# Splitting the overflow phases of a mixture-of-experts stage and guarding their token loads

## The edit

Each overflow phase becomes two half phases of two tiles; a tile now holds the same half (of the contraction for gate and up, of the output columns for down) of two visits' weights. In the list of steps the half phases stand between fixed phases one by one, and some lifts stand elsewhere. A split gate or up keeps its PSUM bank from the first half to the second. ScalarE reads the number of visits, and the load of an overflow round's token rows has the condition that the round has a visit.

```diff
-    ("up", 1), ("lift", 3), ("turn", 1), ("gate", 8), ("down", 1),
-    ("gate", 2), ("up", 8), ("up", 2), ("lift", 9), ("turn", 2), ("turn", 8), ("gate", 3), ("down", 2), ("down", 8),
-    ("up", 3), ("lift", 4), ("turn", 3), ("gate", 9), ("down", 3),
...
-    ("gate", 6), ("up", 6), ("lift", 7), ("up", 10), ("turn", 6), ("turn", 10), ("gate", 7), ("down", 6), ("down", 10),
+    ("up", 1), ("gate", 8, 0), ("turn", 1), ("gate", 2), ("gate", 8, 1), ("lift", 3), ("down", 1), ("up", 8, 0),
+    ("up", 2), ("up", 8, 1), ("turn", 2), ("gate", 3), ("turn", 8), ("down", 8, 0), ("lift", 9), ("down", 2), ("down", 8, 1), ("lift", 4),
...
+    ("up", 6), ("up", 10, 1), ("turn", 6), ("gate", 7), ("turn", 10), ("down", 10, 0), ("down", 6), ("down", 10, 1),
     ("up", 7), ("spread", 0), ("turn", 7), ("down", 7))
...
+            for i, (n, w, part) in enumerate(PHASES):
+                for j in range(2):
+                    spill = (layer[0], n - BASE, w, part, 2 * j) if n >= BASE else None
...
+                places = [(t, half_n) for t in ts] if p < BASE else [(t, n) for t in ts for n in range(2)]
+                n = P // len(places)
...
+                if part != 1:
+                    pe_open(pe, u)
+                for h in range(2) if part is None else (part,):
...
+                if part != 0:
+                    ins.then_inc(work_full, 1)
...
+            act.wait_ge(visits_ready, st.layer + 1)
+            visits = act.value_load(visit_tile[0:1, SPILL:SPILL + 1], min_val=0, max_val=SPILL)
...
+                if n < BASE:
+                    act.dma_start(waiting(n), rows).then_inc(tokens_in[i % 2], 16)
+                else:
+                    act.dma_start(waiting(n), rows, cond=visits > 4 * (n - BASE)).then_inc(tokens_in[i % 2], 16)
...
+                    if w == 2:
+                        units = down_units(moes[layer], n)
+                        sp.wait_ge(work_full, units[half_n if part is None else part] + 1)
+                    elif part == 0 or (part is None and half_n == 0):
+                        sp.wait_ge(half_used, 2 * ROUNDS * layer + sum(o < 2 and q != 1 for _, o, q in PHASES[0:i]) + 1)
...
+                    layer, quad, w, part, j = at.spill
+                    j += half_n
+                    src = stream[bass.ds(firsts[j] + (2 * w + moe_tile[layer]), 1), :, part * TILE // 2:part * TILE // 2 + TILE // 2]
                     sp.dma_start(slot_of(at.slot, lo, TILE // 2), src.rearrange("a p n -> p (a n)"),
-                                 cond=visits > 4 * quad + j % 4).then_inc(to[at.slot], 16)
+                                 cond=visits > 4 * quad + j).then_inc(to[at.slot], 16)
```

More of the change, by code:

```diff
@@ L54 @@
 DOUBLES = (ROUNDS + 1) // 2
-MOE_TILES = 3 * (NEXP + SPILL)
 EARLY = 4
@@ L58 @@
     ("gate", 0), ("up", 0), ("lift", 8), ("lift", 2), ("turn", 0), ("gate", 1), ("down", 0),
-    ("up", 1), ("lift", 3), ("turn", 1), ("gate", 8), ("down", 1),
-    ("gate", 2), ("up", 8), ("up", 2), ("lift", 9), ("turn", 2), ("turn", 8), ("gate", 3), ("down", 2), ("down", 8),
-    ("up", 3), ("lift", 4), ("turn", 3), ("gate", 9), ("down", 3),
-    ("gate", 4), ("up", 9), ("up", 4), ("lift", 5), ("turn", 4), ("turn", 9), ("gate", 5), ("down", 4), ("down", 9),
-    ("lift", 10), ("up", 5), ("lift", 6), ("turn", 5), ("gate", 10), ("down", 5),
@@ L64 @@
-    ("gate", 6), ("up", 6), ("lift", 7), ("up", 10), ("turn", 6), ("turn", 10), ("gate", 7), ("down", 6), ("down", 10),
+    ("up", 1), ("gate", 8, 0), ("turn", 1), ("gate", 2), ("gate", 8, 1), ("lift", 3), ("down", 1), ("up", 8, 0),
+    ("up", 2), ("up", 8, 1), ("turn", 2), ("gate", 3), ("turn", 8), ("down", 8, 0), ("lift", 9), ("down", 2), ("down", 8, 1), ("lift", 4),
+    ("up", 3), ("gate", 9, 0), ("turn", 3), ("gate", 4), ("gate", 9, 1), ("lift", 5), ("down", 3), ("up", 9, 0),
+    ("up", 4), ("up", 9, 1), ("turn", 4), ("gate", 5), ("turn", 9), ("down", 9, 0), ("lift", 10), ("down", 4), ("down", 9, 1), ("lift", 6),
@@ L65 @@
+    ("up", 5), ("gate", 10, 0), ("turn", 5), ("gate", 6), ("gate", 10, 1), ("lift", 7), ("down", 5), ("up", 10, 0),
+    ("up", 6), ("up", 10, 1), ("turn", 6), ("gate", 7), ("turn", 10), ("down", 10, 0), ("down", 6), ("down", 10, 1),
     ("up", 7), ("spread", 0), ("turn", 7), ("down", 7))
 UNITS = {"gate": 1, "up": 1, "lift": 2, "turn": 1, "spread": 1, "down": 2}
-PHASES = [(n, ("gate", "up", "down").index(kind)) for kind, n in STEPS if kind in ("gate", "up", "down")]
-ORDER = [n for kind, n in STEPS if kind == "up"]
@@ L69, with units_taken @@
-DOWNS = [n for kind, n in STEPS if kind == "down"]
-LIFTS = [n for kind, n in STEPS if kind == "lift"]
-GATES = [n for kind, n in STEPS if kind == "gate"]
+def units_taken(kind, n, part=None):
+    if part is None:
+        return UNITS[kind]
+    return 1 if kind == "down" or part == 1 else 0
+PHASES = [(step[1], ("gate", "up", "down").index(step[0]), step[2] if len(step) > 2 else None)
+          for step in STEPS if step[0] in ("gate", "up", "down")]
+ORDER = [n for n, w, part in PHASES if w == 1 and part != 0]
@@ L72 @@
+DOWNS = [n for n, w, part in PHASES if w == 2 and part != 1]
+LIFTS = [step[1] for step in STEPS if step[0] == "lift"]
+GATES = [n for n, w, part in PHASES if w == 0 and part != 1]
 assert GATES == [0, 1] + LIFTS
@@ L191, in schedule @@
         add("norm2", i, unit=1, sq=8, h=1, rstd=1)
-        add("moe", i, unit=11 + sum(UNITS[kind] for kind, _ in STEPS), tile=MOE_TILES, acc=1)
+        add("moe", i, unit=11 + sum(units_taken(*step) for step in STEPS), tile=2 * len(PHASES), acc=1)
         add("residual", i, x=1)
@@ L197, in schedule @@
         after.source = st
-    assert n["tile"] == NTILES + 2 * (MOE_TILES - 3 * NEXP), n["tile"]
+    assert n["tile"] == NTILES + 2 * (2 * len(PHASES) - 3 * NEXP), n["tile"]
     return out, n
@@ L220, in tile_table @@
         if layer:
-            for i, (n, w) in enumerate(PHASES):
-                for j in range(2 if n < BASE else 4):
-                    spill = (layer[0], n - BASE, 4 * w + j) if n >= BASE else None
+            for i, (n, w, part) in enumerate(PHASES):
+                for j in range(2):
+                    spill = (layer[0], n - BASE, w, part, 2 * j) if n >= BASE else None
                     add(layer[0] * len(PHASES) + i, spill, None if spill else fixed + 6 * n + 2 * w + j)
@@ L1393, in moe_steps, with down_units @@
             u, out = st.at["unit"] + 11, []
[L1394 to L1397, removed]
+            for step in STEPS:
+                part = step[2] if len(step) > 2 else None
+                out.append((step[0], step[1], part, u))
+                u += units_taken(*step)
+            held = {(kind, n): u for kind, n, part, u in out if part == 1 and kind != "down"}
+            return [(kind, n, part, held.get((kind, n), u)) for kind, n, part, u in out]
         def moe_table(st):
-            return {(kind, n): u for kind, n, u in moe_steps(st)}
+            return {(kind, n): u for kind, n, part, u in moe_steps(st) if part != 1}
+        def down_units(st, n):
+            return [u + h for kind, m, part, u in moe_steps(st) if (kind, m) == ("down", n) for h in range(2 if part is None else 1)]
         def asked(tt):
@@ L1488, in pe_moe @@
                 pe_gather(pe, j, u0 + 7 + j)
[L1490 to L1494, removed]
             def several_experts(p, w, half_n, to, lhs, steps):
-                ts = tiles_of(p, w)
-                n = P // len(ts)
+                lo = t0 + 2 * PHASES.index((p, w, None if p < BASE else half_n))
+                ts = [lo, lo + 1]
                 for t in ts:
-                    if half_n == 0:
+                    if p >= BASE or half_n == 0:
                         pe_tile(pe, t)
-                    else:
+                    if p >= BASE or half_n == 1:
                         pe.wait_ge(second_landed[tiles[t].slot], 16 * tiles[t].second)
+                places = [(t, half_n) for t in ts] if p < BASE else [(t, n) for t in ts for n in range(2)]
+                n = P // len(places)
                 for k, start, stop, ready in steps:
@@ L1507, in several_experts @@
                         wait_evacuated(pe, [ready])
-                    for i, t in enumerate(ts):
+                    for i, (t, at) in enumerate(places):
                         ins = mm(pe, to[n * i:n * i + n], lhs(k, n * i, n * i + n),
-                                 slot_of(tiles[t].slot, half_n * TILE // 2 + (k % 4) * 512, 512), start, stop)
+                                 slot_of(tiles[t].slot, at * TILE // 2 + (k % 4) * 512, 512), start, stop)
                 return ins
@@ L1525, in add_rows, with product @@
                             ins.then_inc(acc_full, 1)
-            def product(kind, p, u):
+            def product(kind, p, part, u):
                 w = 0 if kind == "gate" else 1
-                if kind == "gate" and p in LIFTS:
+                if kind == "gate" and p in LIFTS and part != 1:
```

(67 more changed lines are left out.)

## The computation

```python
def hierarchical_moe(hin, w_group, b_group, w_router, b_router, w_gate, w_up, w_down):
    ...
    e_val, e_idx = lax.top_k(e_logits, EXPERT_TOP_K)          # 2
    ...
    flat_idx = g_idx * EXPERTS_PER_GROUP + e_idx              # which of 16
    gates = jnp.sum(jax.nn.one_hot(flat_idx, N_EXPERTS, dtype=jnp.float32)
                    * (g_w * e_w)[..., None], axis=1)
    y = jnp.zeros((b * s, d), jnp.float32)
    for e in range(N_EXPERTS):
        hid = jax.nn.silu(xt @ w_gate[e]) * (xt @ w_up[e])    # 1024 -> 512
        y = y + gates[:, e:e + 1] * (hid @ w_down[e]).astype(jnp.float32)
    return y.astype(hin.dtype).reshape(b, s, d)
```

## The kernel as it stood

| what | value |
|---|---|
| time, median of 3 runs | 2501.78 us (2493.5 to 2502.87) |
| the profiled execution's own time; its span | 2495.39 us; 2493.7 us |
| busy: TensorE matmul; VectorE; ScalarE | 94%; 41%; 22% |
| stream queue (q1): bytes, share of 16 engines | 470.60 MB, 49.1% |
| ScalarE's queue (q10): bytes, share | 11.74 MB, 1.3% |
| first expert layer, experts' phases | about 1790 to 2030 us |
| second expert layer, experts' phases | about 2232 to 2475 us |
| one evacuation of a PSUM bank by ScalarE (128x512) | 597 ns |

### One profiled run, no edit

One profiled execution on the slowest core, in us unless ns is written; L12 is line 12 of the kernel. 1 busy time (PEld: TensorE's weight loads), 2 busy tenths in 40 slices (PEclk: granted clock), 3 DMA queues, 4 the chain that ended last, 5 costly groups with the idle time before them and its releaser, 6 DMA issues.

```text
span 2493.7 us, 30564 instructions
## 1 busy us (share of the span) xinstructions
PE 2345.1 (94%) x12016; PEld 1546.9 (62%) x12016; DVE 1017.3 (41%) x2423; ACT 554.3 (22%) x1338; POOL 65.4 (3%) x107
## 2 busy tenths in 40 slices
PE   7999999989999999999999999998998889998897
PEld 5689547668945768954777964776432358642333
DVE  1546761566675244776244776242000018210001
ACT  2423012343201232300233310231111122311111
POOL 1000000000000000000000010000000000000000
PEclk9999999999999999999999999998999999999999
DMA  9436653403665323675333676524999993389996
GB/s 361 177 132 242 265 206 140 161 35 143 264 236 204 131 102 135 231 275 200 141 131 107 231 274 257 178 112 162 359 358 382 372 374 143 118 335 419 378 368 261
DMA packets 68062, 567.53 MB, mean 228 GB/s; under 512 B 7241, under 2 KB 9602, under 8 KB 20306
## 3 DMA queue, kind: packets, MB, share of 16 engines
q1 hardware_dynamic: 47232, 470.60, 49.1%
q0 software_dynamic: 15696, 83.24, 8.7%
q10 hardware_dynamic: 4994, 11.74, 1.3%
HBM read 688.72 MB, written 26.45 MB: 287 GB/s over the span
## 4 chain that ended last, share of the span: by engine, by line
PE 82%; DMA 11%; DVE 4%; ACT 2%; issue 1%; SPq 1%; POOL 0%; DVEq 0%; ACTq 0%
PE work L480 64%; PE acc L480 17%; DMA weight_ring<-in_stream 5%; DMA ada_ring<-in_stream 2%; DMA bias<-in_stream 2%; PE acc L534 1%; PE work L534 1%; DMA bias<-bias_copies 1%; SPq L2896 0%; DVE oT L2074 0%; DMA bias_rows<-att 0%; DMA bias_copies<-bias_rows 0%; DVE att L2382 0%; DVE big L2313 0%; DVE att L2231 0%
## 5 line engine op out<-in xcount | busy, mean ns | idle before, releaser
L480 PE MATMUL work<-hT,weight_ring 128*128 128x256 f32 (+1 forms) x1856 | 372.0, 359 | 3.8 <-ACT hT L1628 2.2
L480 PEld LDWEIGHTS work<-hT,weight_ring 128*128 128x128 f32 x1856 | 324.0, 191 | 45.6 <-issue 7.9
L480 PE MATMUL work<-weight_ring,big 128*64 128x512 f32 (+2 forms) x1248 | 282.7, 590 | 14.2 <-DMA weight_ring<-in_stream 11.1
L480 PE MATMUL work<-oT,weight_ring 128*128 128x256 f32 (+1 forms) x1280 | 249.2, 352 | 0.0
L480 PEld LDWEIGHTS work<-oT,weight_ring 128*128 128x128 f32 x1280 | 216.6, 193 | 25.6 <-issue 2.2
L480 PE MATMUL work<-weight_ring,att 128*64 128x512 f32 (+2 forms) x736 | 214.7, 594 | 13.4 <-DMA ada_ring<-in_stream 6.9
L1581 ACT ACTIVATE big<-work 128x512 f32<-128x512 f32 x133 | 76.7, 597 | 589.0 <-PE work L480 437.7
L480 PEld LDWEIGHTS work<-weight_ring,big 128*64 128x64 f32 (+2 forms) x1248 | 85.5, 127 | 137.5 <-issue 135.6
L2797 DVE TENSOR_TENSOR big<-work,big 128x512 f32<-128x512 f32 x16 | 11.1, 692 | 378.0 <-PE work L480 378.0
L480 PE MATMUL work<-bias,big 128*64 128x512 f32 (+1 forms) x320 | 146.1, 607 | 5.4 <-DMA weight_ring<-in_stream 4.7
L480 PE MATMUL work<-weight_ring,hT 128*128 128x512 f32 x288 | 129.8, 603 | 16.6 <-DMA weight_ring<-in_stream 10.9
(11 more groups left out here) (351 smaller groups left out, 3029.7 us busy)
## 6 DMA issues: line engine op xcount, KB each, us to landing
weight_ring<-in_stream SPq DMA_DIRECT2D x120, 2048.0 KB
weight_ring<-in_stream SPq DMA_DIRECT2D x226, 1024.0 KB, 8.6
ada_ring<-in_stream SPq DMA_DIRECT2D x56, 1024.0 KB
bias<-in_stream SPq DMA_DIRECT2D x56, 1024.0 KB
ada_ring<-in_ada_stream POOLq DMA_DIRECT2D x48, 1024.0 KB, 7.0
expert_rows<-oT POOLq DMA_DIRECT2D x20, 512.0 KB, 8.3
hT<-token_rows ACTq DMA_DIRECT2D x18, 512.0 KB, 8.5
token_rows<-bias POOLq DMA_DIRECT2D x11, 512.0 KB, 17.5
```

The costliest lines, as they stand in the source:

```text
L480: return pe.matmul(o, a, b, start=start, stop=stop, skip_group_check=True)
```

## Forecast, written ahead of the run

The prediction took waiting for weights to bound both expert stages. Taking 14 us for transfer gaps and 6 us for skipped token loads, together 20 us, from 2501.78 gave about 2481 us, expected between 2464 and 2501.

## Timing with the edit

The edit saved 0.93% of the run time.

The changed kernel took 2472.86 us (median of 4 runs, 2469.45 to 2478.06) against 2499.66 us of the kernel before (4 runs, 2493.5 to 2502.87): a ratio of 0.9907, 95% interval 0.989 to 0.9925, or 27 us by the medians. The profiled execution took 2469.45 us, its span is 2467.7 us against 2493.7.

The account below looks back on a forecast made before the run.

Parts of the forecast that it names:

- The expert stages wait for weights: Both expert stages: 29.3% of the wait chain is stream tile loads, single links 21.00 us against 7.05 us on TensorE.
- The gaps in the transfers come from the ring: Expert stages: overflow phases take four of six tile slots, delaying the next fixed phase's loads; halving returns 14 us.
- Skipped token loads bring 6 us: Overflow rounds without a visit: five token loads of 0.52 MB fall away, 1.3 us each at 400 GB/s, so 6 us.
- The way to the other side: Split products hold a PSUM bank; TensorE waits two 0.6 us evacuations at 18 phases a layer: 43 us, slower with 0.08.
- The sum: Whole kernel: 14 us from transfer gaps and 6 us from skipped token loads, 20 us of 2501.78, about 2481 us.
- the ring term: Expert stages: 14 us, two thirds of the transfers' missing time, come back when two fixed phases can be in flight.
- the token term: Overflow rounds without a visit: 6 us from five skipped token loads of 0.52 MB.

## Review

### Why the prediction was right

The main cause of the measured outcome is the ring of tile slots. An overflow phase before reserved four of six slots, nearly all of them empty, so that the next fixed phase's weights could only be loaded into the slots of the fixed phase just being used. With half phases of two tiles between the fixed phases, two fixed phases' weights can be under way. With the half phases alone, and no condition on the token loads, the kernel took 2475.39 us against 2493.64 of the kernel before, timed beside it (18 us); with the halves put one behind the other again, in the old order of steps, it took 2493.76 us; and with overflow phases that take no slots at all, in the old order of steps and with stand-in data for their weights, the first expert layer took 258.9 us in place of 284.6 (270.7 with the change).

The gain is bounded by TensorE. Its work in the first layer is 260 us before and 261 us after; what the change took away is idle time, 23.9 us down to 9.9. With no slots held by overflow phases 3.6 us of idle time were left.

Point by point:

- *The expert stages wait for weights: the chain of waits gave 29.3% to loads, with links of 21.00 us against 7.05 us for "two phases on TensorE".* That weights are waited for was right, but the reading made TensorE look far less loaded than it is, and this step was wrong. The 64 matmul records of 7.05 us are one overflow phase, not two phases: the trace holds two records for each matmul (transposes apart), and an overflow phase's gate, up or down has 32 matmuls. The scatter shows it; its eight matmuls are 16 records in the kernel before:

```profile
2029.31 3.69 PE L480 MATMUL acc<-att,oT 128*128 128x256 f32 x16 [0.78 <-ACT oT L1581]
```

  A link of the chain that is a load of 21 us doesn't mean that TensorE stood still for 21 us; it worked on tiles already there. The waits say what it lost: from 1750 to 2110 us 11.2 + 10.3 us for weights before and 4.4 + 2.0 us after. These are lines of the changed kernel's waits of TensorE (engine, line, released by: us in total, times, longest):

```profile
PE work L489 <- DMA weight_ring<-in_stream: 4.4, 5, 1.4
...
PE work L489 <- ACT att L1594: 2.1, 3, 0.7
PE work L489 <- DMA bias<-in_stream: 2.0, 1, 2.0
```

- *The gaps in the transfers come from the ring, and two thirds of 22 us, 14 us, come back.* The mechanism was right; the term was a little small: 18 us were measured for the half phases alone (by the ratio 0.76%, from 0.62 to 0.91%). The term was sized by the transfers' missing share, and TensorE's idle time would have been the better measure, because it is what the end of the stage gains: its waits for weights went from 21.5 to 6.4 us in the first layer and from 23.5 to 12.5 us in the second (from 2200 us on in the kernel before, from 2180 us on in the changed one), 26.1 us together, in the whole change.
- *Skipped token loads bring 6 us.* Only the bytes were right (five loads, 2.62 MB), and this step was wrong. With these loads skipped and nothing else changed the gain was 2.3 us, with an interval from 5.7 us faster to 0.7 us slower. The 6 us took it that bytes taken from the queues shorten the stage at the full rate; but in the old order the transfers waited for slots part of the time, with a share of 0.85 from 1960 to 2000 us whether these loads were skipped or not. Beside the half phases, skipping them may be worth more: the first layer took 274.6 us with the loads and 270.7 us without them, but that is one profile of each, and the intervals of the two kernels' times overlap.
- *The way to the other side: a half product that holds a PSUM bank makes TensorE wait for evacuations, 43 us in all.* It didn't come. The count was too high as well: a layer has nine overflow phases, 18 halves, and only the six of gate and up hold a bank from one half to the other. The one new line of more than half a microsecond among TensorE's waits is ScalarE's writing of the transposed hidden rows (`ACT att` above), 2.1 us in each layer.
- *2481 us, from 2464 to 2501.* Measured 2472.86 us: 27 us less than before by the medians where 20 were forecast. The sum is partly luck: the ring term was too small (14 for 18 us), the token term too large (6 for 2.3 us), and the two errors cancel. Measured apart, the two parts add up to 20.5 us, inside the interval of the whole change (18.7 to 27.5 us). Where the other 6 us of the 27 come from is open: from the skipped loads beside the half phases, or from the level of the kernel before, which itself varied from a median of 2499.66 us beside the change to 2493.64 us beside the experiments.

The change gets 13.9 us in the first layer, where the kernel whose overflow phases take no slots gets 25.6. The idle time that it leaves fits the two slots that each half phase still holds: the share of the transfers is 0.95 to 1.00 where the kernel without such slots has 1.01. No run varied that number alone. In the second layer the chain of waits now ends in the way of an overflow round's rows out to HBM and back (11.58 us to write, 5.99 us to gather), but TensorE waited only 0.4 us for them: it waited 2.4 us for weights of the last phase until 2442.46 us, and then had that phase and the scatter to work on.

### What to carry to other kernels

In a ring filled in order, a reserved slot holds back the loads behind it even when its own load is skipped: count the empty slots between two loads that matter, and spread or drop them. Size such a gain by the idle time of the compute engine in that stage, not by the share of the chain that is loads: the one is what can be won, the other runs beside work. Skipping a few bytes paid little here while the transfers waited for slots (2.3 us, not told apart from nothing).

### What the runs showed of the hardware

The DMA engines of the one core moved 421 to 422 GB/s for 160 us on end in the kernel whose overflow phases take no slots (1800 to 1960 us), with a DMA share of 1.01. That is all queues together (packets, MB, share of 16 engines; 67.47 MB in all):

```profile
q1 hardware_dynamic: 8451, 61.57, 92.2%
q0 software_dynamic: 1008, 3.67, 5.6%
q10 hardware_dynamic: 576, 2.10, 3.3%
```

The weights' loads of 1 MB from SyncE's queue (q1) make 385 GB/s of it, with the token rows (q10) 398 GB/s from HBM into the core's own memory; the queue q0 writes the experts' rows out to HBM. The Trainium skill's page "DMA: Bandwidth & Descriptors", section "Specifications", gives 435 GB/s as the ceiling of the fabric; the trace's 422 GB/s lies just below it. The same section of the Trainium skill gives about 358 GB/s as the limit of HBM for one core, which is half of a stack's 716 GB/s; here the loads from HBM alone made 398 GB/s, and the measurement decides.
